# A hybrid trunk that streams its weights: attention's memory laid out in another order, and later transfers of four blocks

### What does this kernel compute?

```python
z = rms_norm(h, norm_g[0]) @ w_in_ab
q, k, v, gate_a, u_b, gate_b = jnp.split(z, AB_SPLITS, axis=-1)
y_a = window_attention(q, k, v, rel_bias, attn_sinks) * jax.nn.silu(gate_a)
y_b = multiscale_pool(u_b, w_pool, pool_scale) * jax.nn.silu(gate_b)
h = h + jnp.concatenate([y_a, y_b], axis=-1) @ w_out_ab
z = rms_norm(h, norm_g[1]) @ w_in_c
val, glu_gate, gate_c = jnp.split(z, 3, axis=-1)
y_c = conformer_conv(val, glu_gate, dw_w, dw_b, ln_g, ln_b) * jax.nn.silu(gate_c)
h = h + y_c @ w_out_c
out = rms_norm(h, final_norm_g)[:, N_META:]
```

### What does the change do?

The pairs of slots become ten. Attention's tiles are laid out so that what is needed last lies in front: the bias is split in two transfers (rounds 0 to 3, rounds 4 and 5), `qT` in three tiles. One pair of slots in `attn` opens at the end of ga (block 32 of it), the other at block 22 of gb. A new pair in `work` (`more_p`) is open from the end of kv to block 20 of gb, and again from the end of pool to the end of gc 0; the pair `more_h` is open up to the end of pool. For that VectorE prepares all eight parts of the pooling after attention, and the residual `h` and the gain `gf` are loaded after pool. Each transfer takes the pair that opens first. From gc 0 on (blocks from the end of out0, but not the last 12 blocks) the pairs 0 and 1, 2 and 3, and the two of `attn` are each filled by one transfer of four blocks, 32 KB from each partition's row, which waits until both pairs are free.

```diff
-MORE = 4
+MORE = 5
...
-def slots():
-    free = [0] * PAIRS + [end("kv", 0)] + [end("gb", 0)] * 2 + [end("kv", 0)]
-    for c in range(0, CHUNKS, ROW):
-        if c + ROW > end("u", 0):
-            free[PAIRS + MORE - 1] = CHUNKS
-        pair = free.index(min(free))
-        after[c] = free[pair]
-        free[pair] = c + ROW
...
+POOL_FROM = place("gb", 0, 20)
+ATTENDED = place("gb", 0, 22)
+
+def loads():
+    room = [[(0, CHUNKS)] for _ in range(PAIRS)] + [
+        [(end("kv", 0), CHUNKS)],
+        [(end("ga", 0), CHUNKS)],
+        [(ATTENDED, CHUNKS)],
+        [(end("kv", 0), end("pool", 0))],
+        [(end("kv", 0), POOL_FROM), (end("pool", 0), end("gc", 0))]]
+    free = [0] * len(room)
+    four = {p: (p - p % 2, p - p % 2 + 1) for p in (0, 1, 2, 3, PAIRS + 1, PAIRS + 2)}
+    out, slot, after = [], {}, {}
+    c = 0
     while c < CHUNKS:
+        open_ = {p: min(max(free[p], a) for a, b in spans if c + ROW <= b)
+                 for p, spans in enumerate(room) if any(c + ROW <= b for _, b in spans)}
+        pair = min(open_, key=lambda p: (open_[p], p))
+        pairs = four.get(pair, (pair,)) if end("out0", 1) <= c < CHUNKS - 12 else (pair,)
+        n = ROW * len(pairs)
+        after[c] = max(open_[p] for p in pairs)
+        slot.update({c + i: ROW * pairs[0] + i for i in range(n)})
+        out.extend([(c, 1), (c + 1, 1)] if c in (0, CHUNKS - 2) else [(c, n)])
         c += n
+        for p in pairs:
+            free[p] = c
+    return out, slot, after
...
+        more_p = work(ROW * CH)
...
-        more_a = [attn(ROW * CH) for _ in range(2)]
+        more_a = attn(2 * ROW * CH)
...
-                for c, n in transfers():
+                for c, n in TRANSFERS:
...
-                        if SLOT[c] // ROW in (PAIRS, PAIRS + 3):
+                        if SLOT[c] // ROW in (PAIRS, PAIRS + 3, PAIRS + 4):
                             sp.wait_ge(hn_ready, 4)
-                        if SLOT[c] // ROW in (PAIRS + 1, PAIRS + 2):
+                        if SLOT[c] // ROW == PAIRS + 1:
+                            sp.wait_ge(s_out, 4)
+                        if SLOT[c] // ROW == PAIRS + 2:
                             sp.wait_ge(yaT_ready, GROUPS)
...
                     k0 = 4 * i
+                    if i == 0:
+                        dve.wait_ge(chunks_used, POOL_FROM)
...
                     softmax_max(r)
-                    if r < 2:
-                        pool_tokens(r)
                     attention_out(r, softmax_sum(r))
...
-                for i in range(2, 8):
+                for i in range(8):
                     pool_tokens(i)
...
-                        act.dma_start(bias, bias_in).then_inc(bias_in_s, 16)
+                        act.dma_start(bias_first, bias_in[:, 0:4 * HEADS_R, :]).then_inc(bias_in_s, 16)
+                        act.dma_start(bias_last, bias_in[:, 4 * HEADS_R:, :]).then_inc(bias_in_s, 16)
...
                 act.wait_ge(chunks_used, end("u", 0))
-                act.dma_start(h.rearrange("p g n c -> p (g n c)"), rows_in).then_inc(h_in, 16)
-                act.dma_start(gf.rearrange("p n c -> p (n c)"), gf_in).then_inc(gf_in_s, 16)
...
+                act.wait_ge(chunks_used, end("pool", 0))
+                act.dma_start(h.rearrange("p g n c -> p (g n c)"), rows_in).then_inc(h_in, 16)
+                act.dma_start(gf.rearrange("p n c -> p (n c)"), gf_in).then_inc(gf_in_s, 16)
```

More of the change, by code:

```diff
@@ L98, in end @@
     return place(name, k, NCH[name] - 1) + 1
-def transfers():
-    out, c = [], 0
-    while c < CHUNKS:
-        n = 1 if c < 2 or c >= CHUNKS - 2 else ROW
-        out.append((c, n))
-        c += n
-    return out
-def slots():
-    free = [0] * PAIRS + [end("kv", 0)] + [end("gb", 0)] * 2 + [end("kv", 0)]
-    slot, after = {}, {}
-    for c in range(0, CHUNKS, ROW):
-        if c + ROW > end("u", 0):
-            free[PAIRS + MORE - 1] = CHUNKS
-        pair = free.index(min(free))
-        after[c] = free[pair]
-        free[pair] = c + ROW
-        slot.update({c + i: ROW * pair + i for i in range(ROW)})
-    return slot, after
-SLOT, USED_BEFORE = slots()
+POOL_FROM = place("gb", 0, 20)
[11 more added lines that the diff above has]
+    c = 0
+    while c < CHUNKS:
+        open_ = {p: min(max(free[p], a) for a, b in spans if c + ROW <= b)
[6 more added lines that the diff above has]
+        out.extend([(c, 1), (c + 1, 1)] if c in (0, CHUNKS - 2) else [(c, n)])
+        c += n
+        for p in pairs:
+            free[p] = c
+    return out, slot, after
+TRANSFERS, SLOT, USED_BEFORE = loads()
 LANDED = {}
 _count = [0] * ROW * (PAIRS + MORE)
-for _c, _n in transfers():
+for _c, _n in TRANSFERS:
     _count[SLOT[_c]] += 16
@@ L159, in build @@
         warm = sb("warm", [P, 1])
-        mu = sb("mu", [P, NEW])
+        mu = own_store[:, KB * OWN:KB * OWN + NEW]
         def carver(store, size):
@@ L187, in build @@
         more_h = work(ROW * CH, 0)
[L189 to L193, removed]
+        more_p = work(ROW * CH)
+        attn = carver(sb("attn", [P, 13952]), 13952)
+        half = HEADS_R * KEYS
+        bias_last = attn(2 * half, 0).rearrange("p (e k) -> p e k", k=KEYS)
+        qT_last = attn(STRIP).rearrange("p (b c) -> p b c", b=4)
         kT = attn(KV * KEYS).rearrange("p (s k) -> p s k", s=KV)
@@ L198, in build @@
         root0 = lg_store[:, 0:3 * SUMS].rearrange("p (i k) -> p i k", i=3)
-        pt = attn(2 * STRIP).rearrange("p (n c) -> p n c", n=2)
+        bias_first = attn(4 * half, KB * OWN + GROUPS * STRIP).rearrange("p (e k) -> p e k", k=KEYS)
+        qT = [attn(STRIP).rearrange("p (b c) -> p b c", b=4) for _ in range(2)] + [qT_last]
+        q = attn(GROUPS * STRIP).rearrange("p (g c) -> p g c", g=GROUPS)
+        ya = q
         sga_store = attn(GROUPS * STRIP)
@@ L202, in build, with bias_of @@
         vT = sga_store[:, 0:2 * KEYS].rearrange("p (b k) -> p b k", b=2)
+        pt = attn(2 * STRIP).rearrange("p (n c) -> p n c", n=2)
         pa = attn(4 * HN).rearrange("p (k t) -> p k t", k=4)
         pb = attn(4 * HN).rearrange("p (k t) -> p k t", k=4)
+        def bias_of(r, n):
+            rows, first = (bias_first, 0) if r < 4 else (bias_last, 4)
+            return rows[:, HEADS_R * (r - first):HEADS_R * (r - first + n), :]
         yT = attn(KB * OWN, 0).rearrange("p (k t) -> p k t", k=KB)
         yb = attn(GROUPS * STRIP).rearrange("p (g c) -> p g c", g=GROUPS)
-        more_a = [attn(ROW * CH) for _ in range(2)]
+        more_a = attn(2 * ROW * CH)
         junk = attn(STRIP)
@@ L218, in build @@
                for half in (prod_store[:, 0:KB // 2 * NEW], attn(KB // 2 * NEW, 0))]
[L220 to L225, removed]
+        rooms = [(0, raw[:, :, :].rearrange("p n w -> p (n w)")), (ROW * PAIRS, more_w), (ROW * (PAIRS + 1), more_a),
+                 (ROW * (PAIRS + 3), more_h), (ROW * (PAIRS + 4), more_p)]
         def block_of(c, at, n):
-            i = CH * (SLOT[c] % ROW) + at
-            return pair_of_slots(c)[:, i:i + n]
+            first, room = [r for r in rooms if r[0] <= SLOT[c]][-1]
+            i = CH * (SLOT[c] - first) + at
+            return room[:, i:i + n]
         ps = ctx.enter_context(nc.psum_tensor("ps", [P, 8, STRIP], F32))
@@ L346, in _ @@
                 nc.gpsimd.memset(sq_all[:, KEYS:], 1.0).then_inc(ones_set, 1)
-                pool.wait_ge(bias_in_s, 16)
+                pool.wait_ge(bias_in_s, 32)
                 pool.wait_ge(cols_in_s, 16)
                 for g in range(GROUPS):
-                    rows = bias[:, 8 * g:8 * g + 8, :]
+                    rows = bias_of(2 * g, 2)
                     nc.gpsimd.tensor_tensor(rows, rows,
@@ L452, in task @@
                                     mm = nc.tensor.matmul(ps[TG * s:TG * s + TG, 6 + par, KEYS * b:KEYS * b + KEYS],
-                                                          qT[rows, r // 2, 2 * (r % 2) + b, TG * s:TG * s + TG],
+                                                          qT[r // 2][rows, 2 * (r % 2) + b, TG * s:TG * s + TG],
                                                           kT[rows, s, :], start=True, stop=True)
@@ L634, in softmax_max @@
                         lg.rearrange("p (a b) k -> p a (b k)", a=2), ps[:, 6:8, 0:2 * KEYS], SCALE,
-                        bias[:, HEADS_R * r:HEADS_R * r + HEADS_R, :].rearrange("p (a b) k -> p a (b k)", a=2),
+                        bias_of(r, 1).rearrange("p (a b) k -> p a (b k)", a=2),
                         ALU.mult, ALU.add).then_inc(s_out, 1)
@@ L872, in queries_t @@
                     act.wait_ge(q_turned, g + 1)
-                    copy(qT[:, g, :, :].rearrange("p b c -> p (b c)"), ps[:, bank, :], qT_ready)
+                    copy(qT[g].rearrange("p b c -> p (b c)"), ps[:, bank, :], qT_ready)
                 queries_t(0, 6)
```

### What did one profiled run look like?

One profiled execution on the slowest core, in us unless ns is written; L12 is line 12 of the kernel. 1 busy time (PEld: TensorE's weight loads), 2 busy tenths in 40 slices (PEclk: granted clock), 3 DMA queues, 4 the chain that ended last, 5 costly groups with the idle time before them and its releaser, 6 DMA issues.

```text
span 1207.4 us, 22562 instructions; the slowest of 8 cores (1167.5 to 1207.4 us)
## 1 busy us (share of the span) xinstructions
PE 1149.3 (95%) x10790; PEld 404.1 (33%) x10790; DVE 308.9 (26%) x345; ACT 73.7 (6%) x155; POOL 11.6 (1%) x9
## 2 busy tenths in 40 slices
PE   6999999999999999999999999999999999877776
PEld 3445534334444433333333333333333332211211
DVE  2111323112046210000100007509239058400000
ACT  1000011121000000000101000000000000100000
POOL 0003000000000000000000000000000000000000
PEclk9999999999999999999999999999999999999999
DMA  8999899999999999999999999999999999999995
GB/s 366 424 425 426 322 429 408 359 354 350 392 423 427 424 426 420 418 421 397 423 428 427 427 428 426 426 428 427 426 427 426 426 429 427 427 427 427 427 428 226
DMA packets 36235, 494.15 MB, mean 409 GB/s; under 512 B 4144, under 2 KB 4400, under 8 KB 6064
## 3 DMA queue, kind: packets, MB, share of 16 engines
q1 hardware_dynamic: 34992, 486.29, 96.2%
q10 hardware_dynamic: 1152, 6.43, 1.3%
HBM read 491.66 MB, written 1.05 MB: 408 GB/s over the span
## 4 chain that ended last, share of the span: by engine, by line
PE 83%; DMA 15%; DVE 1%; ACT 0%; SPq 0%; issue 0%; ACTq 0%
PE ps L383 77%; DMA attn<-w_stream 12%; PE ps L417 4%; DMA raw<-w_stream 3%; PE ps L490 1%; PE ps L452 0%; DVE attn L810 0%; PE ps L436 0%; PE ps L462 0%; PE ps L477 0%; PE ps L478 0%; PE ps L463 0%; DVE attn L807 0%; PE ps L507 0%; SPq L324 0%; SPq L328 0%
## 5 line engine op out<-in xcount | busy, mean ns | idle before, releaser
L383 PE MATMUL ps<-raw,own 128*32 128x512 f32 x3712 | 410.7, 596 | 2.4 <-DMA raw<-w_stream 2.4
L383 PE MATMUL ps<-raw,work 128*32 128x512 f32 x1888 | 212.8, 601 | 31.8 <-DMA raw<-w_stream 31.8
L383 PEld LDWEIGHTS ps<-raw,own 128*32 128x32 f32 x3712 | 126.7, 110 | 265.7 <-issue 261.2
L383 PEld LDWEIGHTS ps<-raw,work 128*32 128x32 f32 x1888 | 67.5, 111 | 168.4 <-issue 130.7
L383 PE MATMUL ps<-attn,own 128*32 128x512 f32 x1024 | 112.1, 592 | 0.0
L383 PE MATMUL ps<-work,own 128*32 128x512 f32 x896 | 99.8, 593 | 0.0
L383 PE MATMUL ps<-raw,attn 128*32 128x512 f32 x864 | 94.4, 592 | 0.0
L781 DVE TENSOR_TENSOR work<-attn,cols 128x1984 f32<-128x1984 f32 x32 | 71.2, 2225 | 1.1
L784 DVE TENSOR_REDUCE attn<-work 128x64 f32<-128x1984 f32 x32 | 71.0, 2220 | 1.1
L383 PEld LDWEIGHTS ps<-attn,own 128*32 128x32 f32 x1024 | 33.1, 110 | 76.7 <-issue 76.4
L763 DVE SCALAR_TENSOR_TENSOR attn<-ps,root,attn 128x256 f32<-128x256 f32 x12 | 5.1, 479 | 206.1 <-ACT attn L936 206.1
(11 more groups left out here) (128 smaller groups left out, 383.5 us busy)
## 6 DMA issues: line engine op xcount, KB each, us to landing
raw<-w_stream SPq DMA_DIRECT2D x153, 2048.0 KB, 18.5
attn<-w_stream SPq DMA_DIRECT2D x43, 2048.0 KB, 24.6
work<-w_stream SPq DMA_DIRECT2D x32, 2048.0 KB, 18.0
work<-x_t SPq DMA_DIRECT2D x7, 416.0 KB, 17.9
attn<-bias_in ACTq DMA_DIRECT2D x1, 2496.0 KB, 24.3
raw<-w_stream SPq DMA_DIRECT2D x2, 1024.0 KB, 6.6
attn<-w_stream SPq DMA_DIRECT2D x2, 1024.0 KB, 35.0
work<-rows_in ACTq DMA_DIRECT2D x1, 1536.0 KB, 13.9
```

Source lines behind the costliest of these rows:

```text
L383: mm = nc.tensor.matmul(ps[TG * s:TG * s + TG, bank + i, :], stationary(j, s, g), block_of(c, STRIP * s, STRIP), start=j == 0 and onto is ...
```

### How fast was the old version?

| what | value |
|---|---|
| time, median of 3 runs | 1210.96 us (1209.5 to 1211.13) |
| the profiled execution's own time | 1209.35 us |
| its span on the slowest core (core 2) | 1207.4 us |
| spans of cores 0, 4, 6 | 1206.0, 1205.4, 1205.7 us |
| TensorE matmul busy | 1149.3 us, 95% of the span |
| VectorE busy / ScalarE busy | 308.9 us, 26% / 73.7 us, 6% |
| DMA | 494.15 MB, mean 409 GB/s |
| chain that ended last | PE 83%, DMA 15%, DVE 1% |
| TensorE waiting for the blocks in raw, attn, work | 34.3, 9.1, 4.5 us |
| two blocks, from issue to landing (median, into raw) | 18.5 us |

### What did the forecast say?

TensorE and the DMA limit in turn, the stream setting the end. Three to four blocks of extra lead, 7.5 to 10 us, and up to 2 us from 32 KB rows were to give 1202 us, range 1195 to 1208.

### Did it help?

New time over old: 1.0238, so slower.

The changed kernel takes 1238.68 us (1238.56 to 1238.82, 4 runs) against 1210.3 us of the kernel before (4 runs): ratio 1.0238, 95% interval 1.0226 to 1.0251. It is 28 us slower. The profiled execution has a span of 1236.6 us on its slowest core, core 6.

The account below looks back on a forecast made before the run.

Parts of the forecast that it names:

- large transfers cost at most the slots that come free only together: After gc 0 and vg: 16 slots hold about 12 blocks of lead, so three to four blocks gained, 7.5 to 10 us.
- slow large transfers or no free slot in vg for 12 us: Last 590 us: transfers of four 2% slower per byte, 12 us, or no free slot in vg; about 1214 us; slower 0.05.
- between vg's end and the last four blocks: From 977.7 to 1192 us: about 88 blocks landed at 2.46 us each, so the lead was about 8 of 16 slots.
- four blocks of lead from attention would be carried to the end, 9.8 us: Early attention slots: stream about four blocks further ahead; lead 6 in place of 2 after gc 0, about 12 for 8 after vg.
- The stream sets the end: At the end TensorE uses up the lead, then waits for the stream; the stream's lead after vg decides the end.
- TensorE's time up to out0's end did not move: Up to vg's end TensorE's time stays; the pooling behind attention falls into time when VectorE is nearly idle.
- Rows of 32 KB did quicken the stream a little: Transfers of four blocks: rows of 32 KB may quicken the stream, counted at up to 2 us.

### Why was the prediction wrong?

The forecast was 1202 us, 8 us faster, with 1195 to 1208 as its range. The kernel took 1238.7 us, against 1210.3 before.

**The main cause is one transfer.** From the end of out0 on, four blocks go by one transfer into two neighbouring pairs of slots. Which pair is next is decided by the pair that opens first; its partner is taken along whatever it holds. At block 204 the partner was the pair that blocks 202 and 203 had just been sent to. So this transfer could only go when TensorE had used block 203, at the end of out0. SyncE waited 46.0 us for that, and as it issues in order, nothing else was loaded: the stream ran at 90, 1 and 0 GB/s in the three stretches from 555 to 593 us. The Trainium skill says on its page "DMA: Bandwidth & Descriptors", section "Anatomy of one DMA — SWDGE (gpsimd) path", that the DMA engines themselves don't wait on semaphores and that such a wait happens on the issuing sequencer before dispatch. The trace agrees: SyncE is held for 46.0 us, and the DMA share is 0.00 from 570 to 593 us. The lead was used up, TensorE waited 12.5 us for the four blocks, and the stream, which sets the end, lost 35.4 us of its time (what it fell short of 427 GB/s from 555 to 607 us). The size fits: the stream was allowed 18 blocks ahead up to there and 4 with this transfer, and 14 blocks at 2.46 us are 34.4 us. With the transfers of four begun at block 244, where the first of them waits 13.3 us but the stream goes on at 428 GB/s from earlier transfers, the kernel took 1205.7 us. Begun so that the stream lost 10.2 or 19.0 us, it took 1214.0 and 1222.8 us. Without large transfers it took 1208.7 us. So the standstill costs 33.0 us against 1205.7 us, and what the change brings otherwise takes some 4 us of that back (1205.7 us is 0.9969 of the kernel before), which leaves 28 to 29 us.

**The step that failed first: large transfers cost at most the slots that come free only together.** The forecast counted their steady state, 16 slots with about 12 blocks of lead, and put nothing for the first of them, which it did not follow through the order of slots. The code gives it: the open time of a transfer is the later of its two pairs, and nothing makes the pairs of a group stand next to each other in the order before. The way to a slower time that the forecast named, slow large transfers or no free slot in vg for 12 us, was of the right family but in another place and a third of the size. In vg there was no such loss: from 700 to 900 us the stream ran at 429 GB/s, 427 before. (A small slip beside it: between vg's end and the last four blocks 87 blocks land at 2.46 us each, not 88, which changes nothing here.)

**The second step that failed: four blocks of lead from attention would be carried to the end, 9.8 us.** The slots did open earlier and the stream did run faster in attention, 381 GB/s in place of 354 from 210 to 300 us. But a lead is worth something only if nothing later caps it. In u and out0 TensorE sets the pace, so the stream fills its slots there in either order. The kernel before, too, had caught up by 448 us: it ran at 425 GB/s from 400 to 448 us, where the new order ran at 356. There the new order had its slots full, and for some blocks their number falls from 18 to 16 (block 156, the first of them, waits 12.1 us for its slot), since one pair in `work` closes with pool's end and the other opens only behind it; 16 is also what the kernel before has from block 144 on. Worked out from the rates in four windows, 118.8 MB came in from 150 to 448 us before, and 118.3 MB in the new order with transfers of two. With the new order of memory and transfers of two blocks throughout, the kernel took 1208.7 us, ratio to the kernel before 0.9995 (0.9985 to 1.0004); with the slots of attention opened late again besides, 0.9991 (0.9981 to 1.0001). So the early slots brought nothing that can be measured in place of 9.8 us.

**What held.** The stream sets the end, and what it loses by gc 0 the kernel loses at its end, but for some 2 us: 35.4 us of lost stream made it 33.0 us slower than the same kernel without a standstill. TensorE's time up to out0's end did not move with the pooling put behind attention (592 to 593 us in both), and with transfers of two blocks vg too ended at 977.7 us as before; only the standstill moved it. Rows of 32 KB did quicken the stream a little, as forecast: with transfers of four from block 244 it moved 430 GB/s in place of 427 from 1050 to 1180 us, where it sets the pace (429 on another core). That alone makes 0.9 us; the kernel was 3.0 us faster than without large transfers. Part of the rest lies in the last transfers: on the slowest core of each, the stream ran at 366 GB/s in place of 224 from 1184 to 1187 us, some 1 us more. Why, and where the remainder comes from, stays open.

### What carries over to other kernels?

When one queue loads a ring of slots in order, write out for every transfer which use it waits for and how far ahead of it the stream may then stand. Where slots are joined for larger transfers in mid-stream, look at the first joined transfer above all: if the stream already runs as far ahead as its slots allow, every block that this transfer gives up is lost (14 blocks, 35.4 us here). Where it does not, as at block 244 here, the same kind of wait cost the stream nothing. Before giving memory to a deeper lead, look for the next stage with the other engine as its limit: there the lead fills up anyway, and here the early slots brought nothing.

### What did the runs show of the hardware?

A stalled stream also slows TensorE behind the wait. TensorE was nearly idle for 12.5 us, and the granted clock was 0.59 over the stretch from 593 to 607 us, a mean over its two levels: 1.00 (2.4 GHz) as the pause began, 0.50 (1.2 GHz) from 596 to 608 us, and 1.00 again from 610 us. The first four blocks behind the pause took 9.25 us, while four blocks at the end took 7.12 us; whether these 2.1 us made the kernel longer is not shown, as the stream sets the end. The Trainium skill's page "TensorE: Matmul & The Clock Gate", section "What's actually happening", says that an idle TensorE falls to the lower level. This trace agrees. Transfers of four, begun at block 244, had the same side effect where the stream sets the pace. From 1050 to 1180 us TensorE waited for blocks 8 times, up to 5.5 us at a time and 24.7 us in all, where with transfers of two it waited 25 times, up to 2.2 us and 31.9 us in all. The granted clock was 0.91 with them and 1.00 without, and TensorE was busy for 105.3 us in place of 97.7. The kernel was no slower for it, 1205.7 us in place of 1208.7: the stream ended last.
